# Joint attention: the gather ticks of the sample tiles halved, the rest spread over prompt attention

## The chip, the cores and the metric

The kernel runs on one core of a Trainium2 chip. The metric is the device time of one execution in microseconds; the time before is the median of three runs.

## The reference

One layer of a decoder for 1024 prompt tokens and 64 sample tokens (8 sequences of 8). What matters here is two of its three branches.

```
idx, valid = select_keys(indexer_scores(qi, wi, ki_all), qpos, n_sel)   # 256 keys of 4104 for each sample token
kg = cache_k[phys, off] (or the new key)      # 256 rows of 8 heads x 64
vg = cache_v[phys, off] (or the new value)
oa = softmax(q . kg) @ vg                     # sparse attention of the samples
om = softmax(qm . mem_k) @ mem_v              # memory attention, 4 heads, 256 memory tokens
```

The prompt tokens have the same two branches; their sparse attention is computed here as dense causal attention with a mask of the chosen keys. The branches are then gated, summed and fed to a feed-forward part.

## The kernel before

The program has stages one behind the other. The ones that the change touches are the fifth and sixth.

**The joint sample attention** (class `Gather`). Each of the 64 sample tokens has its own 256 key rows and 256 value rows in HBM. They are fetched by POOL with indirect DMAs, 128 rows of 512 numbers (256 KB) each: two for the keys of a token (`pool_keys`, L692, into `k_rows_got`) and two for its values (`pool_values`, L702, into `v_rows_got`). There are five buffers of each. DVE multiplies the key rows by the token's query, spread over the partitions (L866), and sums (L871): the score of the token. Sixteen tokens make a pair; when its scores are there, PE turns them (L732 to L738), DVE, ACT and DVE make the softmax (L835, L791, L839, L841), PE turns the probabilities (L744), DVE places them (L852), and PE then multiplies each token's value rows (`mix`, L762). ACT copies the result out (L795), PE turns it (L724) and DVE places it (L829).

This work is cut into 81 ticks, 0 to 80. Tick n has the score of token n (n below 64), and on POOL the keys of token n + 3 and the values that tick n + 2 will mix. Values are mixed 20 ticks behind: the 16 tokens of a pair in 11 ticks, two, one, two, one and so on. A key buffer is free when its score is done, so POOL's tick n waits for score n - 2:

```
        if n >= self.K_SLOTS:
            pool.wait_ge(self.dotted, n - self.K_SLOTS + 1)
...
        for k in range(4) if n == 0 else (n + 3,):
            if k < 16 * NPAIR:
                self.pool_keys(pool, k)
        for v in self.uses(n + 2):
            self.pool_values(pool, v)
```

**The hosts.** The ticks have no time of their own. `gather_ticks` (L883) deals them out to the iterations of two other stages, and each engine runs its part of a tick at the end of its part of the iteration.

`stage_memory_attention` (L895) has 18 iterations: 8 prompt tiles of 128 tokens, 8 sample tiles of 8 tokens, and 2 that drain. Iteration i has the scores of tile i (PE L958), its negative maximum (DVE L1021) and exponential (ACT L1065), the turning of sample i + 1's cached keys (PE L945, copied by DVE L1029 and ACT L1073), the normalising and turning of tile i - 1 (DVE L1011, PE L970) and the mix of tile i - 2 (PE L986). A sample tile needs its own 512 KB of cached keys (`memc_k`) and of cached values (`memc_v`), which SP loads (L923, L928) into two buffers each; in SP's order the keys of sample s + 4 stand behind the values of sample s + 2, which wait for the mix of sample s.

`stage_prompt_attend` (L2094) has 32 steps, four (pairs of heads) for each of 8 query blocks, and 3 that drain. Step n has the scores of a query block b against b + 1 key blocks (PE L2143, L2149), the maximum (DVE L2217), exponential (ACT L2295), the turning of step n - 1 (PE L2166, copied by DVE L2230 and ACT L2279) and the product with the values of step n - 2 (PE L2191). A step's cost grows with b, and `gather_ticks` gives it ticks by the weight b + 2.

The two stages are blocks of the program with a meeting of the engines between them (L916).

Of the kernel before, what the change touches and what calls it, by code (L numbers as in the profile page):

```python
# [24 lines left out]
NSEQ, TDEC = 8, 8  # L25
NS = NSEQ * TDEC
NT = SEQ + NS
QB = SEQ // P
# [853 lines left out]

def gather_ticks():  # L883

    ticks = [[2 * i, 2 * i + 1] for i in range(QB + NSEQ + 2)]
    done = 2 * len(ticks)
    weight = [b + 2 for b in range(QB) for _ in range(HEADS // 2)] + [2, 2, 2]
    for n in range(len(weight)):
        upto = 2 * (QB + NSEQ + 2) + (Gather.TICKS - 2 * (QB + NSEQ + 2)) * sum(weight[:n + 1]) // sum(weight)
        ticks.append(list(range(done, upto)))  # L890
        done = upto
    return ticks
# [1843 lines left out]
def build(nc, io):  # L2736
    with ExitStack() as ctx:
# [61 lines left out]
        with ExitStack() as c_gather, ExitStack() as c:  # L2799
            mkvT, mkv = sb("mkvT", [P, 8, NMEM], c=c), sb("mkv", [P, 2, 1024], c=c)  # L2800
            stage_second_products(nc, m, mkvT, mkv, gemm)
            c_a.close()
            end_phase()
            gather = Gather(nc, m, c_gather)
            ticks = gather_ticks()
            stage_memory_attention(nc, m, mkvT, mkv, gather, ticks[:QB + NSEQ + 2])
            c.close()
            c_w.close()
            stage_prompt_attend(nc, m, gather, ticks[QB + NSEQ + 2:])
# [76 lines left out]
```

## Time and profile before

| | before |
|---|---|
| three runs, us | 2480.91, 2475.35, 2483.32; median 2480.91 |
| profiled execution, us | 2479.28 (span 2477.7) |
| granted TensorE clock, mean | 0.944 |
| PE busy | 2210.3 us, 89% |
| DVE busy | 1365.9 us, 55% |
| ACT busy | 594.7 us, 24% |
| POOL busy | 807.3 us, 33% |
| memory attention (first POOL fetch to the last) | about 973.6 to 1167.3 us |
| prompt attention (first POOL fetch to DVE's last copy) | about 1172.0 to 1403.4 us |

The shares are means over a program whose other stages are matrix products; the two stages of the change are 430 of its 2478 us, and are read by stretches of their own. A row of a timeline has the start, the duration, the engine, the line and the operation, how many instructions stand in the row, and in brackets how long the engine sat idle before it and what ended that. "issue" is idle time for which no wait is seen.

### The profile page before, as it was taken

To read this page: it belongs to the slowest core of one execution; us is meant where nothing else is said; L and a number is where in the kernel's file an instruction comes from. 1 tells how busy PE (TensorE), PEld (TensorE's weight loads), DVE (VectorE), ACT (ScalarE), POOL (GpSimd) and SP (SyncE) were. 2 spreads that over 40 slices of the span, in tenths; PEclk is the share of its full clock that TensorE was granted. 3 is DMA by queue.
4 is the path that set the end of the run, shared out by engine and by line. 5 is a ranking of instruction groups with operands and counts; after the bars stand their busy time and mean duration, and the time that the engine had idled before them with its cause. 6 is when DMAs were issued, how large, how long until landed. Compare 5 with 4: busy or idle time off the path is not lost. (4 is left out here: it accounts for less than half of the span.)

```text
span 2477.7 us, 37159 instructions
## 1 busy us (share of the span) xinstructions
PE 2210.3 (89%) x14090; PEld 2028.4 (82%) x14090; DVE 1365.9 (55%) x2222; ACT 594.7 (24%) x1064; POOL 807.3 (33%) x591
## 2 busy tenths in 40 slices
PE   5969999997899966666778799899999999999997
PEld 5928888787899955555455699898999999999997
DVE  5078999999889993975676445333211211121123
ACT  4162222321132210321333312222211211111112
POOL 4103432311111211576765324342322322322321
PEclk8989999998999988875889899999999999999999
DMA  5003222332223225587874444311111111111112
GB/s 182 23 22 78 60 60 73 97 115 85 78 98 96 88 80 216 190 290 239 267 233 142 145 138 133 126 58 34 41 44 51 42 41 53 43 38 47 43 34 97
DMA packets 231678, 249.10 MB, mean 101 GB/s; under 512 B 37283, under 2 KB 192976, under 8 KB 228989
## 3 DMA queue, kind: packets, MB, share of 16 engines
q1 hardware_dynamic: 184974, 129.15, 17.5%
q0 software_dynamic: 23552, 70.28, 9.1%
q10 hardware_dynamic: 23031, 48.07, 5.2%
q8 instruction: 75, 1.23, 0.2%
q14 instruction: 46, 0.38, 0.0%
HBM read 212.37 MB, written 35.43 MB: 100 GB/s over the span
## 5 line engine op out<-in xcount | busy, mean ns | idle before, releaser
L405 POOL TENSOR_TENSOR ffn_w_lo<-ffn_w_raw,ffn_w_hi 128x1024 fp32r<-128x1024 f32 (+2 forms) x108 | 218.5, 2023 | 533.5 <-ACT ffn_w_hi L203 533.4
L390 PE MATMUL banks<-h_hi,in_w_hi 128*128 128x384 f32 (+1 forms) x1056 | 350.0, 331 | 21.9 <-PEq L1230 13.1
L392 PE MATMUL banks<-h_hi,in_w_lo 128*128 128x384 f32 (+1 forms) x1056 | 346.2, 328 | 0.0
L391 PE MATMUL banks<-h_lo,in_w_hi 128*128 128x384 f32 (+1 forms) x1056 | 345.9, 328 | 0.0
L390 PE MATMUL banks<-ffn_in_hi,ffn_w_hi 128*128 128x384 f32 (+1 forms) x1032 | 338.4, 328 | 5.3 <-POOL ffn_w_lo L405 3.8
L391 PE MATMUL banks<-ffn_in_lo,ffn_w_hi 128*128 128x384 f32 (+1 forms) x1032 | 338.1, 328 | 0.0
L392 PE MATMUL banks<-ffn_in_hi,ffn_w_lo 128*128 128x384 f32 (+1 forms) x1032 | 338.0, 328 | 0.0
L390 PE MATMUL banks<-halves,ffn_w_hi 128*128 128x384 f32 (+1 forms) x846 | 277.7, 328 | 18.7 <-DVE halves L2374 11.2
L392 PE MATMUL banks<-halves,ffn_w_lo 128*128 128x384 f32 (+1 forms) x846 | 277.6, 328 | 0.0
L391 PE MATMUL banks<-halves,ffn_w_hi 128*128 128x384 f32 (+1 forms) x846 | 277.4, 328 | 0.0
L405 POOL TENSOR_TENSOR in_w_lo<-in_w_raw,in_w_hi 128x1024 fp32r<-128x1024 f32 x48 | 127.8, 2666 | 405.4 <-ACT in_w_hi L203 405.3
L390 PEld LDWEIGHTS banks<-h_hi,in_w_hi 128*128 128x128 f32 x1056 | 199.8, 189 | 37.3 <-issue 35.1
L1106 DVE SCALAR_TENSOR_TENSOR room<-room,w_dw 128x1024 f32<-128x1024 f32 x240 | 202.7, 903 | 3.9 <-PEq L1230 1.8
L391 PEld LDWEIGHTS banks<-h_lo,in_w_hi 128*128 128x128 f32 x1056 | 199.8, 189 | 0.3 <-issue 0.2
L392 PEld LDWEIGHTS banks<-h_hi,in_w_lo 128*128 128x128 f32 x1056 | 199.6, 189 | 0.0
L390 PEld LDWEIGHTS banks<-ffn_in_hi,ffn_w_hi 128*128 128x128 f32 x1032 | 194.4, 188 | 6.0 <-issue 4.0
L391 PEld LDWEIGHTS banks<-ffn_in_lo,ffn_w_hi 128*128 128x128 f32 x1032 | 194.4, 188 | 0.0
L392 PEld LDWEIGHTS banks<-ffn_in_hi,ffn_w_lo 128*128 128x128 f32 x1032 | 194.4, 188 | 0.0
L692 POOL DMA_INDIRECT k_rows_got<-in_cache_k,sel_row x128 | 137.5, 1075 | 171.9 <-POOLq L2749 88.2
L203 ACT CAST ffn_w_hi<-ffn_w_raw 128x1024 fp32r<-128x1024 f32 (+2 forms) x108 | 94.2, 873 | 406.4 <-PE banks L392 313.9
L390 PEld LDWEIGHTS banks<-halves,ffn_w_hi 128*128 128x128 f32 x846 | 160.1, 189 | 19.2 <-DVE halves L2374 11.5
L1598 DVE TENSOR_SCALAR_CACHE_REDUCE mask<-room,sel_cand 128x384 bf16<-128x384 f32 (+1 forms) x186 | 163.7, 942 | 1.1
(367 smaller groups left out, 3880.1 us busy)
## 6 DMA issues: line engine op xcount, KB each, us to landing
in_w_raw<-in_w_in SPq DMA_DIRECT2D x48, 512.0 KB, 3.9
ffn_w_raw<-in_w_ffn_in SPq DMA_DIRECT2D x44, 512.0 KB
merge_gate<-gate_spill_dram SPq DMA_DIRECT2D x24, 544.0 KB, 3.9
ffn_w_raw<-in_w_ffn_out SPq DMA_DIRECT2D x24, 384.0 KB
gate_spill_dram<-second_out ACTq DMA_DIRECT2D x16, 544.0 KB, 2.7
room<-q_spill_dram ACTq DMA_DIRECT2D x8, 1024.0 KB, 6.7
q_spread<-q_spill_dram ACTq DMA_DIRECT2D x8, 1024.0 KB, 5.6
gate_spill_dram<-first_out ACTq DMA_DIRECT2D x8, 544.0 KB, 2.8
```

Source lines behind the costliest of these rows:

```text
L203: self.m.nc.scalar.copy(self.w_hi[:, s, 0:g.kc, :], self.raw[:, s, 0:g.kc, :]).then_inc(self.hi_done, 1)
L390: nc.tensor.matmul(out, self.w_hi[:, s, k, :], g.hi[:, k, a:a + w], start=(k == 0), stop=False)
L391: nc.tensor.matmul(out, self.w_hi[:, s, k, :], g.lo[:, k, a:a + w], start=False, stop=False)
L392: mm = nc.tensor.matmul(out, self.w_lo[:, s, k, :], g.hi[:, k, a:a + w], start=False, stop=(k == g.kc - 1))
L405: self.m.nc.gpsimd.tensor_tensor(self.w_lo[:, s, 0:g.kc, :], self.raw[:, s, 0:g.kc, :], self.w_hi[:, s, 0:g.kc, :], ALU.subtract).then_inc ...
L692: pool.indirect_dma_start(self.keys[:, n % self.K_SLOTS, f, :], None, rows, bass.IndirectOffsetOnAxis(ap=m.sel_row[:, f, n:n + 1], axis=0) ...
L1106: nc.vector.scalar_tensor_tensor(out=dst, in0=src, scalar=m.wdw[:, c, k:k + 1], in1=dst, op0=ALU.mult, op1=ALU.add).then_inc(tap, 1)
L1598: c = nc.vector.tensor_scalar(m.mask[:, MOFF[b]:MOFF[b + 1]], sl(b), lim, 0.0, op, ALU.add, accum_out=cnt[:, j:j + 1])
```

## The change

In memory attention each of the eight iterations of a sample tile now holds one tick in place of two; the prompt tiles and the two iterations that drain keep two. The ticks that are left over go to prompt attention, where the same weights deal them out.

```diff
-    ticks = [[2 * i, 2 * i + 1] for i in range(QB + NSEQ + 2)]
-    done = 2 * len(ticks)
+    ticks, done = [], 0
+    for i in range(QB + NSEQ + 2):
+        n = 1 if QB <= i < QB + NSEQ else 2
+        ticks.append(list(range(done, done + n)))
+        done += n
+    first = done
     weight = [b + 2 for b in range(QB) for _ in range(HEADS // 2)] + [2, 2, 2]
     for n in range(len(weight)):
-        upto = 2 * (QB + NSEQ + 2) + (Gather.TICKS - 2 * (QB + NSEQ + 2)) * sum(weight[:n + 1]) // sum(weight)
+        upto = first + (Gather.TICKS - first) * sum(weight[:n + 1]) // sum(weight)
```

| iteration or step | ticks before | ticks now |
|---|---|---|
| memory attention, prompt tiles 0 to 7 | 0 to 15, two each | the same |
| sample tiles 8 to 15 | 16 to 31, two each | 16 to 23, one each |
| drain 16, 17 | 32 to 35 | 24 to 27 |
| prompt attention, steps 0 to 8 | 36 to 40 (steps 2, 4, 5, 6, 8) | 28 to 33 (steps 1, 3, 4, 5, 7, 8) |
| steps 9 to 17 | 41 to 51 | 34 to 46 |
| steps 18 to 24 | 52 to 63 | 47 to 60 |
| steps 25 to 31 | 64 to 78 | 61 to 78 |
| drain | 79, 80 | 79, 80 |

The added lines shift the later line numbers by four. On DVE, one iteration of a sample tile in memory attention, from the normalising of the tile before to the next one's. Before:

```order
L1008 RECIPROCAL mem_total<-mem_total 8x4
L1011 TENSOR_SCALAR mem_prob<-mem_prob,mem_total 8x256 x4
L1021 TENSOR_REDUCE mem_negtop<-banks 8x2 x2
L1029 COPY mkv<-banks 128x512
L1038 COPY mem_probT<-banks 128x4x8
L866 TENSOR_TENSOR k_rows_got<-k_rows_got,room 128x1024
L871 TENSOR_REDUCE satt_dots<-k_rows_got 128x8x2
L866 TENSOR_TENSOR k_rows_got<-k_rows_got,room 128x1024
L871 TENSOR_REDUCE satt_dots<-k_rows_got 128x8x2
```

Now:

```order
L1012 RECIPROCAL mem_total<-mem_total 8x4
L1015 TENSOR_SCALAR mem_prob<-mem_prob,mem_total 8x256 x4
L1025 TENSOR_REDUCE mem_negtop<-banks 8x2 x2
L1033 COPY mkv<-banks 128x512
L1042 COPY mem_probT<-banks 128x4x8
L866 TENSOR_TENSOR k_rows_got<-k_rows_got,q_spread 128x1024
L871 TENSOR_REDUCE satt_dots<-k_rows_got 128x8x2
```

One score of two has gone.

On POOL, the boundary of the two stages (the last rows of memory attention, the branch out of its block, and the first rows of prompt attention). Before:

```order
L692 DMA k_rows_got<-in_cache_k,sel_row 128x512 x2
L702 DMA v_rows_got<-in_cache_v,sel_row 128x512 x2
L916 UNCONDITIONAL_BRANCH
L2127 UNCONDITIONAL_BRANCH
L692 DMA k_rows_got<-in_cache_k,sel_row 128x512 x2
L702 DMA v_rows_got<-in_cache_v,sel_row 128x512 x4
```

Now:

```order
L692 DMA k_rows_got<-in_cache_k,sel_row 128x512 x2
L702 DMA v_rows_got<-in_cache_v,sel_row 128x512 x2
L920 UNCONDITIONAL_BRANCH
L2131 UNCONDITIONAL_BRANCH
L692 DMA k_rows_got<-in_cache_k,sel_row 128x512 x2
L702 DMA v_rows_got<-in_cache_v,sel_row 128x512 x2
L692 DMA k_rows_got<-in_cache_k,sel_row 128x512 x12
L702 DMA v_rows_got<-in_cache_v,sel_row 128x512 x4
```

POOL's order within itself is the same; the boundary has moved up it by eight ticks, so that the rows with keys alone (x12) now stand in prompt attention.

On PE in prompt attention, the end of step 24 (the product with the values of step 22, then the ticks; x8 is one token's values) and the first turns of step 25. Before:

```order
L2191 MATMUL banks<-att_probT,att_v 64x128 x12
L762 MATMUL banks<-v_rows_got,satt_probT 32x128 x8
L724 MATMUL banks<-ident,satt_out 128x128
L2166 MATMUL banks<-ident,att_prob 128x128 x7
```

Now:

```order
L2195 MATMUL banks<-att_probT,att_v 64x128 x12
L762 MATMUL banks<-v_rows_got,satt_probT 32x128 x24
L2170 MATMUL banks<-ident,att_prob 128x128 x7
```

The third pair, which ended in step 24, now has three tokens there and its last two in step 25.

## Rows read from the trace of the kernel before

**Rows 1.** Windows, of one gather tile (`v_rows_got`, `k_rows_got`), then of all; columns in the first line

```profile
core 0: us, PE busy (x) PEld busy (x) ACT busy (x) POOL busy (x), PEclk, DMA share, GB/s
1172.00:1240.00 68.00, 11.42 (x256) 7.20 (x256) 0.00 (x0) 26.54 (x26) 0.86 0.80 267
1250.70:1335.30 84.60, 10.17 (x256) 7.01 (x256) 0.00 (x0) 43.70 (x42) 0.88 0.73 223
...
core 0: us, DVE busy (x) POOL busy (x), PEclk, DMA share, GB/s
1172.00:1240.00 68.00, 26.75 (x22) 26.08 (x24) 0.86 0.80 267
1250.70:1335.30 84.60, 36.11 (x30) 21.65 (x22) 0.88 0.73 223
...
core 0: us, PE busy (x) PEld busy (x) DVE busy (x) ACT busy (x) POOL busy (x), PEclk, DMA share, GB/s
...
1086.00:1092.60 6.60, 6.43 (x36) 6.06 (x40) 4.13 (x5) 0.77 (x2) 5.30 (x5) 0.50 0.74 243
1180.00:1220.00 40.00, 33.63 (x384) 20.27 (x378) 32.57 (x54) 16.49 (x51) 31.16 (x30) 0.98 0.79 261
```

**Rows 2.** Timeline of POOL: the stage boundary, and two later waits

```profile
1166.31 0.95 POOL L702 DMA_INDIRECT v_rows_got<-in_cache_v,sel_row  x1 [0.30 <-issue]
1172.02 0.94 POOL L692 DMA_INDIRECT k_rows_got<-in_cache_k,sel_row  x1 [4.77 <-POOLq L916]
...
1250.75 1.12 POOL L692 DMA_INDIRECT k_rows_got<-in_cache_k,sel_row  x1 [3.50 <-DVE satt_dots L871]
...
1353.78 0.94 POOL L702 DMA_INDIRECT v_rows_got<-in_cache_v,sel_row  x1 [18.43 <-PE banks L762]
```

**Rows 3.** Timeline of PE in prompt attention

```profile
1227.19 1.08 PE L762 MATMUL banks<-v_rows_got,satt_probT 128*32 128x128 f32 x16 [5.12 <-DMA v_rows_got<-in_cache_v,sel_row]
1230.60 1.08 PE L762 MATMUL banks<-v_rows_got,satt_probT 128*32 128x128 f32 x16 [2.33 <-DMA v_rows_got<-in_cache_v,sel_row]
...
1319.83 1.08 PE L762 MATMUL banks<-v_rows_got,satt_probT 128*32 128x128 f32 x16 [4.79 <-DMA v_rows_got<-in_cache_v,sel_row]
...
1331.34 0.64 PE L762 MATMUL banks<-v_rows_got,satt_probT 128*32 128x128 f32 x16
...
1339.01 0.20 PE L732 MATMUL banks<-smask,spreadb 128*128 128x64 bf16 x1 [0.65 <-DVE room L829]
```

**Rows 4.** Timeline of SP in memory attention: the loads behind the mixes

```profile
1075.55 0.37 SPq L928 DMA_DIRECT2D memc_v<-in_cache_mem_v  x1
...
1092.63 0.37 SPq L928 DMA_DIRECT2D memc_v<-in_cache_mem_v  x1
...
1103.45 0.37 SPq L928 DMA_DIRECT2D memc_v<-in_cache_mem_v  x1
...
1135.62 8.29 SPq L928 DMA_DIRECT2D memc_v<-in_cache_mem_v  x2
```

**Rows 5.** Timeline of PE in memory attention: two turns of cached keys

```profile
1086.17 1.97 PE L945 MATMUL banks<-ident,memc_k 128*128 128x128 f32 x8 [5.58 <-DMA memc_k<-in_cache_mem_k]
...
1099.57 1.09 PE L945 MATMUL banks<-ident,memc_k 128*128 128x128 f32 x8 [2.20 <-DMA memc_k<-in_cache_mem_k]
```

**Rows 6.** DMA issues from 972, 1075, 1092, 1103, 1121 us; last number: us to landing

```profile
memc_k<-in_cache_mem_k SPq DMA_DIRECT2D x2, 512.0 KB, 4.3
...
memc_k<-in_cache_mem_k SPq DMA_DIRECT2D x1, 512.0 KB, 10.2
...
memc_k<-in_cache_mem_k SPq DMA_DIRECT2D x1, 512.0 KB, 6.5
...
memc_k<-in_cache_mem_k SPq DMA_DIRECT2D x1, 512.0 KB, 10.8
...
memc_k<-in_cache_mem_k SPq DMA_DIRECT2D x1, 512.0 KB, 7.9
```

**Rows 7.** The tile `k_rows_got`: the two DVE operations of a score, min/median/max ns

```profile
L871 DVE TENSOR_REDUCE satt_dots<-k_rows_got x64: 1221/1221/1223, 988.4 to 1331.9; 128x16 f32<-128x1024 f32 x64
L866 DVE TENSOR_TENSOR k_rows_got<-k_rows_got,q_spread x32: 1203/1215/1235, 1005.1 to 1330.7; 128x1024 f32<-128x1024 f32 x32
```

**Rows 8.** Timeline of DVE in prompt attention: the start of step 7, and the end

```profile
1194.99 0.41 DVE L2217 TENSOR_REDUCE att_negtop<-banks 128x1 f32<-128x256 f32 x1
...
1402.90 0.47 DVE L829 COPY room<-banks 64x64 f32<-64x64 f32 x2
```

## The prediction

> **What bounds the kernel now.** I read the views in this order. The windows of the two gather tiles show POOL issuing indirect row fetches almost without a pause in two long stretches: 50 in 68.0 us and 64 in 84.6 us, so 1.36 and 1.32 us for one; I count with 1.34 [rows 1]. The POOL timeline says where it stops: from 1167.3 to 1172.0 at the stage boundary (4.77 us), before 1250.75 (waiting for a score on DVE), and 18.43 us before 1353.78 (waiting for PE to use values) [rows 2]. The PE timeline of prompt attention shows the other side: PE waits 5.12, 2.33 and 4.79 us for value rows that POOL issued late [rows 3]. So the middle of prompt attention runs at POOL's pace.
>
> The sample tiles of memory attention are bound differently. SP may load sample s+4's keys only once PE has mixed sample s, so the last four tiles form a chain: mix, key fetch, turn, mix. SP's issues follow five such mixes, the first at 1075.55 and the last at 1135.62, 60.1 us for four intervals [rows 4]; PE waits for the key fetch at each turn [rows 5]; the fetch took 10.2, 6.5, 10.8 and 7.9 us, mean 8.9, against 4.3 us at the start of the stage [rows 6]. The rest of an interval is 0.5 us for SP's issue and turn, turn, mix on PE: 6.5 us from 1086.17 to the issue at 1092.63, with the granted clock at 0.50 of full, its level of 1.2 GHz, and 3.9 us from 1099.57 to 1103.45 [rows 1, 4, 5].
>
> **What moves.** Nothing is added or removed: 256 fetches, 64 scores, 64 mixes. Eight ticks (28 to 35) leave memory attention. POOL issues 2 fetches per tick for a key, and 4 or 2 more in ticks whose number modulo 16 is 2 to 12: 54 fetches in such a burst of 11 ticks, 10 in the five key-only ticks. Counting by this rule, memory attention falls from 116 to 92 fetches and prompt attention rises from 140 to 164. POOL may start tick n when score n-2 is done (five key buffers, keys issued three ticks ahead).
>
> **Memory attention, the gain.** (a) Up to the mix that allows sample 4's keys, DVE loses two scores of 1.215 + 1.221 us [rows 7], 4.9 us; PE's own work then comes close to binding, I take 3.9. (b) The four intervals: POOL's fetches per tile fall from about 10 to 5, so the key fetch has less company. Bounds are 8.9 us (no help, because each burst starts as a score ends, about when SP issues) and 4.3 us (the stage's first fetch); I take 6.5, their middle and one of the four measured. With 0.5 for the issue and 5.8 for PE (three of four at 6.5, one at 3.9) an interval is 12.8 and four are 51.2: gain 8.9. (c) The tail from the last mix to POOL's last issue is 1135.6 to 1167.3, 31.7 us [rows 2, 4]. After, the two trailing iterations still have two ticks each and POOL's last ten fetches (ticks 26 and 27, 10 x 1.34) start once score 24 is done, some 14 us after that mix: 27 us, gain 4.6. POOL sets the end, the boundary's 4.8 us stays. Sum: **17.4 us gained**, prompt attention starts near 1154.6 on POOL where it started at 1172.0.
>
> **Prompt attention, the loss.** Before it took 230.9 us from POOL's start to DVE's last copy (1402.90) [rows 2, 8]. Count from its start. The first burst of tick 34 to 44 used to begin in memory attention: 44 of its fetches were left. Now all 54 are, and they can't begin before score 32, in step 7: before, step 7 began at 1194.99, 23.0 after the start [rows 8]; the same four scores lie ahead of it now, step 7 has a score of its own, and a pair's hand-over (ticks 31 to 35) adds waits in steps 5 to 9. I take 29. POOL has only 14 fetches (19 us) to issue in those 29 us and can't run ahead. Then 54 x 1.34 = 72 to 101, landing and mixing 5, a step with both scores 47 and 48, 11: the next burst starts at **117**, against 78.7 before (1250.75) [rows 2]. That burst takes 72 again and its last values are mixed 5 later, at 194; before this was at 1331.34, 159.3 [rows 3]. From there to the end before was 71.6 us; one step less is left now (7.0 us, 1331.34 to the row at 1339.01 less its 0.65 us wait) [rows 3], 64.6. Steps 28 and 29 now mix five and four values, and only five can be fetched ahead: four more take 8 x 1.3 + 4 = 14 us against 3 us of mixing and some 8 us of a step, so 3 us more. Sum 194 + 64.6 + 3 = 261.6: **30.7 us lost**. DVE's eight extra scores (19.5 us) and PE's mixes lie under POOL's 1.34 us a fetch; if that cover were gone they would show.
>
> Queues: nothing new waits on SP. ACT's loads of the spread queries move with their ticks and are 1 in 4 of them; I cost them at nothing, since ACT works 16.5 of 40 us there [rows 1], and if one were late DVE's score would wait some 5 us once.
>
> Net +13.3 on the profiled execution's 2479.3 is 2492.6; the median of the three runs is 2480.9, 1.6 higher, and I say 2493. A measurement of this kernel can tell about 0.3%, 7.4 us.
>
> **A rule against the change.** The four key fetches took 6.5 to 10.8 us while POOL was issuing all the time, and 4.3 when it had just begun [rows 6]. The Trainium skill, DMA: Bandwidth & Descriptors, Queues, rings and completion order, says that each DMA engine takes turns between the queues that have work, a packet at a time. By it a fetch is only quicker when POOL's queue is empty meanwhile; with a burst released at each tile's score it would stay near 8.9, term (b) would be about 0, and the sum +22. The trace's own 6.5 beside a full POOL queue speaks against a fixed share.
>
> **Rivals.** (1) Forecast: memory attention gives some 17 back, POOL's lost head start costs 31. For: PE waits on value rows; POOL hardly idle from 1172 to 1240. Chance 0.55, +7 to +25. (2) Faster: the key fetch falls to 4.3 and the stalls with it, so PE stays at the higher level: interval 0.6 + 4.3 + 3.9 = 8.8, four 35, gain 33; and POOL runs at 1.25 us a fetch (0.95 + 0.30 in undisturbed rows [rows 2]), 108 fetches x 0.09 = 10 less loss: 20.7 - 33.4 is -12.7, 2467. It decides from a key fetch below about 5.5 us. Against: PE is still idle while it waits, and the granted clock was 0.50 behind such a wait [rows 1]. Chance 0.18. (3) POOL has room: the 18.4 us before 1353.78 show slack; if the ticks spread over it, only scores on DVE's path cost, half of 19.5, so 10 - 17 = -7 to 0: 2476. Against: that slack lies behind the last key, where the moved ticks can't go. Chance 0.17. (4) No help in memory attention, since each tile's burst still runs beside its key fetch (8.9 us, term (b) 0), with some more hand-over stalls: +22 to +30, 2505. For: three of the four fetches beside a full POOL queue took over 7.8 us [rows 6]. Chance 0.10.
>
> **How the numbers follow.** 2493 is case 1. The range leaves out the lower half of (2) and the upper end of (4): 2474 to 2504. Slower by over 0.3%: all of (4) and most of (1), 0.60. Within 0.3%: the low end of (1), most of (3), a little of (2), 0.22. Faster: the rest of (2) and a part of (3), 0.18.
>
> **What would show it.** Key fetches near 6.5 us; POOL's last issue in memory attention near 1150; a long low-activity start of prompt attention on POOL; POOL back to back for two stretches of 54 fetches with PE waiting on value rows in steps 10 to 17 and 19 to 24; the burst of tick 50 about 117 us behind the start; end of prompt attention near 1416. I am wrong if PE waits little for value rows, or if the four intervals fall below 40 us.

## The result, and the profile after

| | change | before |
|---|---|---|
| median, us | 2499.93 (2498.35 to 2502.02, 4 runs) | 2481.0 (2475.35 to 2483.32, 4 runs) |
| ratio | 1.0085, 95% interval 1.0072 to 1.0098 | 1 |
| profiled execution, us | 2500.79 (span 2499.2) | 2479.28 (span 2477.7) |
| granted TensorE clock, mean | 0.939 | 0.944 |
| PE, DVE, ACT, POOL busy, us | 2219.4, 1365.5, 594.2, 805.9 | 2210.3, 1365.9, 594.7, 807.3 |
| memory attention, us | 187.9 | 198.5 |
| prompt attention, us | 261.1 | 230.9 |

The change is 0.85% slower: +18.9 us on the medians, +21.5 on the profiled executions. The busy times of DVE, ACT and POOL hardly differ, so what these three lose is idle time. PE is busy 9.1 us longer for the same matmuls. The granted clock of prompt attention fell from 0.91 to 0.87, that of memory attention is 0.72 in both. Part of the loss may so be slower matmuls; whether the lower clock is a cause or only follows PE's longer waits no run separates, but the pair with half scores below loses 26.0 us of prompt attention with the clock at 0.89 in both. The two stage rows use one definition throughout: memory attention from POOL's first fetch to its first fetch in the next block, prompt attention from there to the start of DVE's last copy (L829). They give −10.6 and +30.2, together +19.6; the remaining 2 us lie outside the two stages.

**Memory attention.** SP's issues behind the first and the last of the five mixes, timeline of SP after:

```profile
1070.19 0.37 SPq L932 DMA_DIRECT2D memc_v<-in_cache_mem_v  x1
...
1122.53 7.16 SPq L932 DMA_DIRECT2D memc_v<-in_cache_mem_v  x2
```

The four intervals between them took 52.3 us, against 60.1 [rows 4]. The landings of the four key fetches behind the first four mixes, DMA issues of after (last number: us to landing):

```profile
memc_k<-in_cache_mem_k SPq DMA_DIRECT2D x1, 512.0 KB, 7.0
...
memc_k<-in_cache_mem_k SPq DMA_DIRECT2D x1, 512.0 KB, 4.9
...
memc_k<-in_cache_mem_k SPq DMA_DIRECT2D x1, 512.0 KB, 8.9
...
memc_k<-in_cache_mem_k SPq DMA_DIRECT2D x1, 512.0 KB, 5.5
```

Their mean is 6.6, against 8.9 [rows 6]. Two waits behind them, timeline of PE:

```profile
1089.41 1.10 PE L949 MATMUL banks<-ident,memc_k 128*128 128x128 f32 x8 [1.83 <-DMA memc_k<-in_cache_mem_k]
1103.67 1.97 PE L949 MATMUL banks<-ident,memc_k 128*128 128x128 f32 x8 [4.42 <-DMA memc_k<-in_cache_mem_k]
```

The waits of the whole stage (us in total, times, longest), before and then after:

```profile
PE banks L945 <- DMA memc_k<-in_cache_mem_k: 17.1, 4, 6.8
...
POOL v_rows_got L702 <- PE banks L762: 0.3, 1, 0.3
```

```profile
POOL v_rows_got L702 <- PE banks L762: 25.8, 4, 9.8
...
PE banks L949 <- DMA memc_k<-in_cache_mem_k: 11.0, 4, 4.4
```

PE's key waits shrank by 6.1 us, as meant, but a new wait has appeared: POOL stands still for 25.8 us until PE has used value rows. What that does to the end of the stage, timeline of POOL after:

```profile
1096.19 0.95 POOL L702 DMA_INDIRECT v_rows_got<-in_cache_v,sel_row  x1 [9.79 <-PE banks L762]
...
1111.42 0.94 POOL L702 DMA_INDIRECT v_rows_got<-in_cache_v,sel_row  x1 [8.03 <-PE banks L762]
...
1123.82 0.95 POOL L702 DMA_INDIRECT v_rows_got<-in_cache_v,sel_row  x1 [7.69 <-PE banks L762]
...
1152.81 0.95 POOL L702 DMA_INDIRECT v_rows_got<-in_cache_v,sel_row  x1 [0.30 <-issue]
1162.23 0.94 POOL L692 DMA_INDIRECT k_rows_got<-in_cache_k,sel_row  x1 [8.48 <-POOLq L920]
```

With one tick per tile, PE mixes a tile's one or two values only once per 10 to 16 us. The five value buffers are full, and POOL, which issues in the program's order, holds all later fetches behind the one that waits: the rows show no fetch, of keys either, in these pauses. From 1123.8 it issues 22 fetches without a pause, to 1153.8. The stage ends there, and then the idle at the boundary is 8.48 us, where it was 4.77 [rows 2].

**Prompt attention.** The same timeline further on, at the two bursts and the late wait:

```profile
1192.28 1.12 POOL L692 DMA_INDIRECT k_rows_got<-in_cache_k,sel_row  x1 [6.95 <-DVE satt_dots L871]
...
1283.33 0.94 POOL L692 DMA_INDIRECT k_rows_got<-in_cache_k,sel_row  x1 [0.71 <-DVE satt_dots L871]
...
1382.65 0.94 POOL L702 DMA_INDIRECT v_rows_got<-in_cache_v,sel_row  x1 [16.23 <-PE banks L762]
```

The burst of tick 34 starts 30.1 us behind the stage's first fetch, the burst of tick 50 at 121.1, where it was 78.7. Windows of all tiles over the two stretches:

```profile
core 0: us, PE busy (x) PEld busy (x) DVE busy (x) ACT busy (x) POOL busy (x), PEclk, DMA share, GB/s
1192.20:1260.20 68.00, 47.58 (x487) 28.44 (x485) 49.93 (x68) 19.35 (x49) 52.74 (x50) 0.84 0.75 232
1283.30:1356.00 72.70, 50.05 (x594) 33.52 (x590) 52.76 (x69) 21.95 (x45) 55.61 (x57) 0.91 0.76 232
```

POOL issues 50 fetches in 68.0 us again, 1.36 each, and then 57 in 72.7, 1.28 each [rows 1]. DVE, though, is busy for 50 of these 68 us, 73%; the experiments come back to that. Timeline of PE: three of the waits for value rows, and the end of the third pair (its last mix, and the turn of its result).

```profile
1231.34 1.08 PE L762 MATMUL banks<-v_rows_got,satt_probT 128*32 128x128 f32 x16 [7.78 <-DMA v_rows_got<-in_cache_v,sel_row]
...
1265.51 1.08 PE L762 MATMUL banks<-v_rows_got,satt_probT 128*32 128x128 f32 x16 [8.01 <-DMA v_rows_got<-in_cache_v,sel_row]
...
1322.45 1.08 PE L762 MATMUL banks<-v_rows_got,satt_probT 128*32 128x128 f32 x16 [5.44 <-DMA v_rows_got<-in_cache_v,sel_row]
...
1355.57 0.64 PE L762 MATMUL banks<-v_rows_got,satt_probT 128*32 128x128 f32 x16 [3.00 <-DMA v_rows_got<-in_cache_v,sel_row]
1356.60 0.33 PE L724 MATMUL banks<-ident,satt_out 128*128 128x128 f32 x1 [0.39 <-ACT satt_out L795]
```

They are longer than before [rows 3]. In the stage's sum of waits after:

```profile
PE banks L762 <- DMA v_rows_got<-in_cache_v,sel_row: 38.8, 15, 8.0
...
POOL k_rows_got L692 <- DVE satt_dots L871: 19.0, 9, 7.0
```

and before:

```profile
PE banks L762 <- DMA v_rows_got<-in_cache_v,sel_row: 22.1, 11, 5.1
...
POOL k_rows_got L692 <- DVE satt_dots L871: 6.8, 3, 3.5
```

So PE waits 38.8 us for value rows (22.1 before), and POOL waits 19.0 us for scores (6.8 before): the two delay each other in turn. Timeline of DVE, the end (before [rows 8]):

```profile
1423.34 0.46 DVE L829 COPY room<-banks 64x64 f32<-64x64 f32 x2
```

### The profile page after: what moved, and what is told of

The parts are those of the page before. It is cut to its first block and busy times, and to the rows that moved or that the text cites. A ratio compares the mean times of both kernels' runs of the same rounds, so it can differ in the third digit from the quotient of the medians.

```text
span 2499.2 us, 37159 instructions
## 1 busy us (share of the span) xinstructions
PE 2219.4 (89%) x14090; PEld 2028.3 (81%) x14090; DVE 1365.5 (55%) x2222; ACT 594.2 (24%) x1064; POOL 805.9 (32%) x591
## 3 DMA queue, kind: packets, MB, share of 16 engines
q1 hardware_dynamic: 184974, 129.15, 17.4%
```

## The experiments

All twelve runs at a glance. The last two columns are the stage times of each profiled execution, by the definition above; they are of one execution, and their sum can stand up to 10 us from what the medians say. The ratios are to runs of the kernel before beside each kernel, whose medians were 2480.07 (half the fetches, drain, flat weights), 2480.29 (half scores, the first two with keys first), 2480.49 (both halves, four ticks) and 2478.34 us (three ticks), so kernels of different groups are better compared by their ratios.

| kernel | median, us | ratio to before, 95% | memory | prompt |
|---|---|---|---|---|
| before | 2481.0 | | 198.5 | 230.9 |
| change | 2499.93 | 1.0072 to 1.0098 | 187.9 | 261.1 |
| half the fetches, table of before | 2437.69 | 0.9803 to 0.9850 | 186.8 | 200.6 |
| half the fetches, change | 2449.00 | 0.9851 to 0.9890 | 172.3 | 224.2 |
| drain of six | 2500.10 | 1.0048 to 1.0092 | 220.5 | 230.0 |
| change, flat weights | 2501.48 | 1.0062 to 1.0101 | 188.4 | 262.8 |
| half scores, table of before | 2444.99 | 0.9836 to 0.9869 | 168.8 | 225.6 |
| half scores, change | 2467.36 | 0.9933 to 0.9966 | 165.5 | 251.6 |
| keys first, table of before | 2475.70 | 0.9960 to 0.9983 | 195.6 | 232.0 |
| keys first, change | 2479.36 | 0.9985 to 1.0009 | 167.8 | 266.4 |
| both halves, table of before | 2404.72 | 0.9681 to 0.9725 | 158.6 | 189.9 |
| both halves, change | 2402.44 | 0.9667 to 0.9709 | 155.5 | 197.2 |
| keys first, four ticks moved | 2482.01 | 0.9998 to 1.0017 | 175.3 | 257.3 |
| keys first, three ticks in four prompt tiles | 2475.40 | 0.9976 to 0.9996 | 211.7 | 204.3 |

### Half the fetches

Made to both kernels, with the semaphore counts to match:

```diff
-        for f in range(2):
+        for f in range(2 if n < self.K_SLOTS else 1):
             pool.indirect_dma_start(self.keys...
-        for f in range(2):
+        for f in range(2 if v < self.V_SLOTS else 1):
             pool.indirect_dma_start(self.values...
```

Table of before:

> The kernel before, in which only the first of the two fetches of a token is made, for keys and for values (but for the first five tokens, which fill the buffers): the second half of the selected rows is left out, all products stay. POOL then issues 27 fetches in a burst of eleven ticks, some 36 us, in place of 54. My theory (prompt attention is bound by POOL's issues in its middle): the value waits of PE vanish, some 20 us in prompt attention, and the four sample-tile intervals fall by some 8: 2450 to 2460 us. Rival (the hosts' own work and the gather's DVE and PE work are the bound): within 8 us of before, 2473 to 2482.

The change:

> The changed kernel with the same halves of the fetches left out as in e1. My theory (the 31 us lost in prompt attention are POOL's lost head start): with POOL no bound the loss goes and the gain in memory attention stays, so this run is 3 to 13 us faster than e1. Rival (the eight moved ticks cost prompt attention their scores on DVE and mixes on PE): it stays 12 to 20 us slower than e1, as the change is slower than before.

Measured: 2437.69 and 2449.00. The first is 12 us below the range expected, since prompt attention gives 30 us in place of 20. The change is still 11.3 us slower than its base, where the theory that POOL's pace is the loss wanted it faster; the rival's range began at 12. The starts of prompt attention on POOL and the ends on DVE, table of before and then the change:

```profile
1161.10 0.94 POOL L692 DMA_INDIRECT k_rows_got<-in_cache_k,sel_row  x1 [6.52 <-POOLq L916]
...
1361.68 0.46 DVE L829 COPY room<-banks 64x64 f32<-64x64 f32 x2
```

```profile
1146.65 0.94 POOL L692 DMA_INDIRECT k_rows_got<-in_cache_k,sel_row  x1 [5.92 <-POOLq L920]
...
1370.80 0.46 DVE L829 COPY room<-banks 64x64 f32<-64x64 f32 x2
```

Prompt attention takes 200.6 and 224.2 us: each of the two is some 30 to 37 us shorter than with all fetches, so the fetches do bound it. Half the fetches are also half the traffic, and no run takes these two apart; but POOL issues back to back in the bursts, 0.30 us between two fetches, and the value rows land in a median of 4.0 us in the kernel before (1172 to 1340 us) and 3.7 with half of them (1161 to 1330 us), so the pace of issuing is the likelier part. Yet 23.6 of the 30.2 us of loss are left for the eight ticks, 3 us for each. From 1125 us to the end of the stage, POOL of the second kernel waits for nearly half of the time (waits, us in total, times, longest):

```profile
POOL v_rows_got L702 <- PE banks L762: 65.1, 18, 28.4
...
POOL k_rows_got L692 <- DVE satt_dots L871: 51.4, 22, 7.4
```

So a second bound must lie right below the first. The suspect is a score on DVE, 2.44 us [rows 7], in the way of prompt attention's own work on DVE; the next two pairs test it.

### Half the scores

In both kernels a score multiplies and sums one half of the key rows:

```diff
-        got = self.keys[:, n % self.K_SLOTS, :, :]
-        query = ...to_broadcast([P, 2, DA])
+        got = self.keys[:, n % self.K_SLOTS, 0:1, :]
+        query = ...to_broadcast([P, 1, DA])
```

Table of before:

> The kernel before with half of each score left out: DVE multiplies and sums only the first 128 of a token's 256 key rows (both fetches are still made), so a score costs DVE about 1.25 us in place of 2.44. After e1 and e2 two theories are left. Theory P (POOL's pace sets prompt attention, and the hosts' path with the scores on it is only the next bound below): DVE's saving shows in the prompt tiles of memory attention, 8 x 2.4 = 19 us, and little in prompt attention: 2455 to 2463 us. Theory D (the scores on DVE are the path in prompt attention too): a further 20 to 30 us go there: 2430 to 2445 us.

The change:

> The changed kernel with half of each score left out as in e5. Theory P: the loss in prompt attention is POOL's, so this is 17 to 22 us slower than e5, as the change is slower than before. Theory D: eight moved ticks cost eight scores of half the length, 10 us less than in full, so it is 8 to 11 us slower than e5.

Measured: 2444.99 and 2467.36, a difference of 22.4 us. The first total lies at the edge of theory D's range, but not for D's reason: prompt attention is only 5.3 us shorter. The difference is theory P's. A half score took 1.37 us on DVE (0.68 + 0.69), more than the 1.25 expected. With DVE relieved little of the loss goes: prompt attention loses 26.0 us of 30.2. Here PE waits for POOL (first line the table of before, second the change):

```profile
PE banks L762 <- DMA v_rows_got<-in_cache_v,sel_row: 20.8, 10, 6.7
```

```profile
PE banks L762 <- DMA v_rows_got<-in_cache_v,sel_row: 38.0, 16, 5.4
```

The change's sum is nearly that of the whole scores, 38.8. The two bounds are not quite independent: in prompt attention a fetch issue took 1.02 us in the mean in the kernel before (142.6 us for 140) and 0.96 with half scores (133.8 for 140). Most of what halving the scores gives comes in memory attention: 198.5 falls to 168.8, and the change's lead there shrinks to 3.3 us.

### Both halves

The edits of both pairs together.

> The kernel before with both suspected covers gone: half the rows fetched from the sixth token on (one fetch of 128 keys and one of values for a token in place of two) and scores over one half of the key rows. Leaves out: most of the second half of the key and value fetches, and the second half of every score. It is the base for the run beside it. If POOL's pace and the scores were all that prompt attention had to wait for in the gather, its stretch falls well below the 200.6 us that halving the fetches alone gave, by some 35 scores at half of 2.44 us where each lies on the path: 170 to 185 us. If what is left is prompt attention's own work on PE, it stays at 190 to 200. Total 2415 to 2437.

> The change with both suspected covers gone, as the run beside it (same parts left out). Theory (two near bounds, POOL's 1.34 us a fetch and the scores with their hand-over on the path; removing one leaves the other's loss): with both halved, eight more ticks cost prompt attention at most eight half scores, 8 x 1.3 = 10 us, in place of 23.6 with halved fetches and 26 with halved scores, while memory attention still gives 10 to 14: the change is then level with the kernel beside it or up to 6 us faster. Rival (the loss comes from something that neither halving touches, such as PE's own waits at a hand-over of a pair or the mixes that move): still 10 us or more slower than the kernel beside it.

Measured: 2404.72 and 2402.44. The intervals of the two ratios overlap, so the change costs nothing that can be told. Prompt attention loses 7.3 us for eight ticks, and the waits of PE for value rows are down to one of 0.9 us. So this tells what neither pair could: one of the two bounds is enough for most of the loss. Halve the fetches and 23.6 us are left (DVE's), halve the scores and 26.0 are left (POOL's), halve both and 7.3 are left. For the base the expectation of 170 to 185 us was too low (189.9): what remains is nearer to prompt attention's own work. Its total, expected at 2415 to 2437, is lower, as memory attention fell to 158.6 us. And memory attention gave the change 3.1 us here, where 10 to 14 were expected.

### The drain of memory attention takes six ticks

```diff
-        n = 1 if QB <= i < QB + NSEQ else 2
+        n = 6 if i >= QB + NSEQ else 1 if i >= QB else 2
```

The eight ticks leave the sample tiles but stay in memory attention, in its two draining iterations.

> Sample tiles with one tick each as in the change, but the two iterations that drain carry six ticks each, so that prompt attention has the ticks of before, 36 to 80. My theory (what counts is the stretch in which POOL had little to issue in the sample tiles; its fetches have to be made up wherever they go): the last mix before the drain comes as early as in the change, about 1122.5, but POOL then has 24 more fetches before the stage ends, some 31 us, and prompt attention takes 231 us as before: 2497 to 2506 us in all. Rival (ticks are dearer in prompt attention than elsewhere): near 2481 or below, since prompt attention is untouched.

Measured: 2500.10, in the range of the theory. Prompt attention is back at 230.0 us, and memory attention has what it lost, 220.5 us. Eight ticks in the drain cost 32.6 us, in prompt attention 30.2. The idle at the boundary is the short one again:

```profile
1192.47 0.95 POOL L692 DMA_INDIRECT k_rows_got<-in_cache_k,sel_row  x1 [4.85 <-POOLq L920]
```

### Flatter weights over prompt attention

```diff
-    weight = [b + 2 for b in range(QB) ...
+    weight = [b + 6 for b in range(QB) ...
```

> The changed kernel with the weights of prompt attention b + 6 in place of b + 2: steps 0 to 8 get ten ticks (28 to 37) in place of six. My theory: POOL's first full burst in prompt attention (tick 34) may start three steps earlier, 8 to 10 us, and the end of the third pair moves up by as much; the early steps grow by DVE's four scores, which partly show: 2488 to 2494 us. Rival (POOL's start is not what counts): 2500 or slower, by the scores in cheap steps.

Measured: 2501.48. The edit did what it says, the ticks come earlier; the ends of the second and third pair on PE, the change and then with flat weights:

```profile
1278.54 0.33 PE L724 MATMUL banks<-ident,satt_out 128*128 128x128 f32 x1 [1.25 <-ACT satt_out L795]
```

```profile
1264.26 0.33 PE L724 MATMUL banks<-ident,satt_out 128*128 128x128 f32 x1 [0.75 <-ACT satt_out L795]
1355.90 0.33 PE L724 MATMUL banks<-ident,satt_out 128*128 128x128 f32 x1 [0.39 <-ACT satt_out L795]
```

The second pair ends 14.3 us earlier, the third at the same time as in the change (1356.60). The head start is gone one pair later, and the stage is not shorter. The theory of the lost head start failed, and the rival's 2500 or slower came: this other place of the ticks within prompt attention costs the same.

### SP loads a tile's keys one place earlier

In SP's order the keys of sample s + 4 now stand ahead of the values of sample s + 2:

```diff
-                for s in range(NSEQ + 1):
+                for s in range(NSEQ + 2):
...
-                    if s >= 1:
-                        if s >= 3:
-                            sp.wait_ge(s_pv, QB + s - 2)
-                        sp.dma_start(cv[:, (s - 1) % 2], m.cache_mem_v[s - 1]...
+                    if s >= 2:
+                        if s >= 4:
+                            sp.wait_ge(s_pv, QB + s - 3)
+                        sp.dma_start(cv[:, s % 2], m.cache_mem_v[s - 2]...
```

Table of before:

> The kernel before with SP's order changed in memory attention: the cached keys of a sample are issued one place earlier, ahead of the values that wait for a mix, so that a key fetch no longer starts only at the mix of four samples before. The products are all there. If the four intervals of 15 us are bound by that chain (my reading), PE's waits for the key fetch (15 us in all) go; POOL, which is busy for nearly all of that stretch, then sets the pace at some 13 us a tile: 8 to 14 us faster than before, 2467 to 2473. Rival (POOL's pace is the bound there already, and the key fetch only looks like it): within 4 us of before.

The change:

> The changed kernel with the same order on SP as e7. With one tick per tile POOL needs only 6.7 us a tile, so without the chain a tile falls from 13 us to the 9 to 10 us that PE's and DVE's own work take: memory attention shrinks by 10 to 14 us and prompt attention stays: 2486 to 2490 us, so 15 to 20 slower than e7. Rival (the values' fetches, now later, take the place of the keys' in the chain): 2496 or slower.

Measured: 2475.70 and 2479.36. The first is 4.6 us faster than the kernel before beside it, between the two ranges expected; the second came out level with the kernel before, better than either range expected. With the table of before, the waits for the cached keys are gone from PE, but memory attention is only 2.9 us shorter. The sum of PE's waits for value rows there, up to 1160 us (the kernel before has no such row there):

```profile
PE banks L762 <- DMA v_rows_got<-in_cache_v,sel_row: 19.2, 7, 7.6
```

The value rows, and so POOL, are the next bound, right behind the key chain. With the change's table, which takes fetches away from the sample tiles, the same edit gives 20 us of memory attention (187.9 to 167.8, where 10 to 14 were expected) and 20.6 on the medians. So the two belong together: fewer ticks pay in memory attention only once the key chain is gone, 27.8 us in place of 10.6. Even then prompt attention takes more back (34.4 us), and the pair with keys first ends 3.7 us apart, the change behind.

### Tables between, keys first

Four ticks moved in place of eight:

```diff
-        n = 1 if QB <= i < QB + NSEQ else 2
+        n = 1 if QB <= i < QB + NSEQ and i % 2 else 2
```

> The order of SP's loads of the cached keys as in the two runs with keys first, and the table between the two: every second sample tile holds one tick (four ticks leave memory attention in place of eight). Nothing is left out. Theory (the loss per moved tick grows once POOL has to wait for PE's mixes in memory attention and issues a backlog behind the last tile, so the first moved ticks are the cheap ones): 2470 to 2474, below both of the two runs with keys first (2475.7 and 2479.4) and below both kernels. Rival (gain and loss are even per tick): 2476 to 2479, between the two.

Measured: 2482.01, above both ranges and both neighbours, though the interval of its ratio overlaps that of the kernel with eight ticks moved. Half of the theory held: the first four ticks give 20.3 us of memory attention, the next four 7.4. What it missed is that the same four cost 25.3 us in prompt attention, and the next four 9.1. The timeline of POOL shows why:

```profile
1146.29 0.94 POOL L692 DMA_INDIRECT k_rows_got<-in_cache_k,sel_row  x1 [9.30 <-POOLq L920]
...
1153.21 0.94 POOL L692 DMA_INDIRECT k_rows_got<-in_cache_k,sel_row  x1 [2.23 <-DVE satt_dots L871]
...
1169.44 0.95 POOL L692 DMA_INDIRECT k_rows_got<-in_cache_k,sel_row  x1 [3.20 <-DVE satt_dots L871]
...
1248.87 0.94 POOL L692 DMA_INDIRECT k_rows_got<-in_cache_k,sel_row  x1 [3.99 <-DVE satt_dots L871]
```

The burst of tick 34 now lies wholly in prompt attention: it starts at 1153.21, 6.9 us behind the stage's first fetch, waits once for a score before tick 36 (1169.44), and its 54 fetches take 75.9 us. With ticks 32 to 35 in memory attention it was already under way at the boundary. The burst of tick 50 starts at 1248.87, 102.6 us behind the stage's first fetch, where it was 79.1 with keys first and the table of before: 23.5 us later, nearly the whole loss. With eight ticks moved it starts at 121.6, 19.0 later again, of which only 9.1 show at the stage's end. The first four ticks moved (32 to 35) carry the burst's first ten fetches; the next four (28 to 31) hold keys alone, save one token's values, and are cheaper in both stages. The granted clock in prompt attention was 0.90, 0.83 and 0.86 with none, four and eight ticks moved, so some of the high price of the first four may be the clock's; that was not tested.

The other way, four ticks more for the prompt tiles:

```diff
-        n = 1 if QB <= i < QB + NSEQ else 2
+        n = 3 if 1 <= i < 5 else 2
```

> The order of SP's loads with keys first, and the table shifted the other way: prompt tiles 1 to 4 of memory attention hold three ticks in place of two, all the sample tiles two, so four ticks come out of prompt attention. Nothing is left out. Theory (the stages trade: a prompt tile pays one score on DVE, 2.44 us, for each tick, 10 us in all, and prompt attention gives back what it lost per moved tick between the tables measured so far, 3.8 to 6 us, 15 to 25 us; but the sample tiles then start with more of the burst before them and POOL stays the bound there, which may cost up to 5 us): 2463 to 2473, below the 2475.7 of the same order of loads with the table of before, and the fastest kernel so far that leaves nothing out. Rival (POOL sets the end of both stages, and the same fetches must be issued: what is added in the prompt tiles comes off nowhere, since the backlog of the sample tiles is what ends memory attention): 2476 to 2486.

Measured: 2475.40, the same as keys first with the table of before (2475.70); the range expected ended at 2473, the rival's began at 2476, so it told them apart poorly, and so does the result: against the kernel before beside each, this one is 2.9 us faster and keys first with the table of before 4.6, and the intervals overlap. The stages trade again: against that kernel, prompt attention is 27.7 us shorter and memory attention 16.1 longer. That profiled execution took 2468.60, the shortest of twelve, and the one it is compared with 2478.80, the longest of eight, so the 11.6 us of difference are not the medians'. The four scores alone would be 9.8 us; the rest of the 16.1 is not accounted for.

## Why the prediction was right, and where it was not

It said 2493.0, slower by 13 us, and the result is 2499.93, inside its range. The direction and the two large terms held; one stage end was mis-sized.

| term | predicted | measured |
|---|---|---|
| (a) up to the mix that allows sample 4's keys | 3.9 gained | 6.2 |
| (b) four intervals | 51.2 us, 8.9 gained | 52.3 us, 7.7 |
| key fetch, mean | 6.5 | 6.6 |
| (c) tail, last mix to POOL's last issue | 27 us, 4.6 gained | 31.2 us, 0.4 |
| idle at the boundary | 4.8, unchanged | 8.5, 3.7 lost |
| memory attention | 17.4 gained | 10.6 |
| burst of tick 34 behind the start | 29 | 30.1 |
| burst of tick 50 | 117 | 121.1 |
| third pair's last mix | 194 | 193.3 |
| prompt attention | 261.6, 30.7 lost | 261.1, 30.2 |

For (a), SP's issue behind the mix stands 101.98 us behind the stage's first fetch before and 95.83 after.

**The step that failed is (c).** It had POOL's last ten fetches start "once score 24 is done", as if only scores held POOL. What held it were the value buffers. The prediction counted that only five values can be fetched ahead, but used this for the last steps of prompt attention alone. In the sample tiles the mixes had become half as frequent too, POOL stood for 25.8 us, and 22 fetches, not ten, were left at the last mix: 22 at 1.36 are the 30 us from 1123.8 to 1153.8. With half the fetches the change's tail is 22.5 us. "POOL sets the end" was right, "the boundary's 4.8 us stays" was not. Together the two account for 7.9 us, (a) and (b) for 1.1 us the other way: 17.4 becomes 10.6.

**Term (b) had the right size and half of its reason.** It was put down to the company of POOL's fetches. With half the fetches and the table of before the four landings are still 9.9, 4.4, 10.2 and 6.2 us (mean 7.7), and the intervals 53.8 us; with half the fetches and the change's table 5.4, 4.9, 8.7, 4.5 (mean 5.9). So less traffic helps, and fewer ticks help at the same traffic per tick; even with about the same five fetches per tile, two half ticks have 7.7 us and one whole tick 6.6. How much of it is when a burst is released, rather than how large it is, no run separates.

**The rule against the change** would have had the key fetch stay near 8.9 us and term (b) near 0. By the measured 6.6 that result does not hold here. The Trainium skill (DMA: Bandwidth & Descriptors, Queues, rings and completion order) says that engines take turns between the queues that have work; the trace does not contradict the turns themselves, since a burst has gaps once POOL waits, and its landings still reach 8.9 us beside a burst.

**Prompt attention** came out to 0.5 us, in part by luck. The 1.34 us a fetch held in the first burst (1.36) and was 1.28 in the second: the burst of tick 50 began 4.1 us later than predicted, and from there to the third pair's last mix took 72.2 us in place of 77, so the two errors cancel, and that mix is within a microsecond. Yet one sentence of that part was too sure: "DVE's eight extra scores (19.5 us) … lie under POOL's 1.34 us a fetch; if that cover were gone they would show". They do show, 23.6 us with half the fetches. But it reads as if the cover were thick, and it is not: half of the fetches saved only 6.6 of the 30.2 us. So the right loss did not by itself show the right cause; POOL's pace is one of two bounds that each give most of it.

**The rivals.** "POOL has room" (2476) failed where the prediction said it would: the slack of 16.23 us before 1382.65 still lies behind the last key. "Faster" (2467) needed key fetches under 5.5 us. Taking the whole key chain away does more than that, and only then does the gain of memory attention come near that rival's 33 us (30.6, from 198.5 to 167.8); prompt attention takes it back, and the time is that of before. "No help in memory attention" (2505) comes close in time, but by a key fetch of 8.9 us that was not seen; what was missing went at the stage's end instead. Of the signs that the prediction named, key fetches near 6.5, PE's waits for value rows, and the burst near 117 were there; POOL's last issue near 1150 came 3 us later, and the end near 1416 came at 1423.

## What to carry to other kernels

Moving work between two stages is worth the difference of their prices per piece, and a price must count what the piece holds up: here, with keys first and by one profiled execution of each kernel, each of the first four ticks cost 6.3 us in prompt attention and gave 5.1 back, each of the next four 2.3 and 1.9. Before costing a stage that receives work by its slowest engine, look for the next bound beneath it: halve each suspect alone and then both, since with two near bounds each single test leaves most of the loss. And where an in-order engine feeds a fixed number of buffers, thinning out the consumer stalls the producer, and the backlog comes due at the stage's end.

## What the runs showed of the hardware that was not expected

The idle of POOL at the boundary of the two blocks has several lengths: 4.77 us before, 4.67 to 4.85 in three other kernels, 5.6 to 6.5 in five, 8.48 in the change and three kernels made from it, 9.30 with four ticks moved. It isn't simply the backlog of fetches: the drain of six issues without a pause from 1137.9 to 1187.6 and has 4.85 us. In the kernel before, in the change and with the drain of six, POOL is the last engine that shows any work ahead of the boundary, so no other engine's late work explains the difference. It is worth up to 4.5 us and stays open.

A cached-key load of 512 KB that SP issues beside POOL's fetches took between 3.8 and 13.8 us in these kernels, and within a stage slow and quick ones often alternate (half scores, table of before: 12.0, 6.4, 13.8, 6.2). What makes them alternate was not tested.
